# Output projection and first MLP product by one Strassen level, in one stream of 36 weight groups

**Profiler page.** How to read it: one execution, slowest core, us unless ns; L and a number is a source line. 1 busy time by engine, 2 the same in 40 slices (tenths; PEclk the granted TensorE clock), 3 DMA queues, 4 the chain that set the end, 5 groups by cost and what they waited for, 6 DMA issues and landing times.

```text
span 1108.7 us, 23843 instructions
## 1 busy us (share of the span) xinstructions
PE 1079.5 (97%) x9693; PEld 1013.1 (91%) x9693; DVE 705.1 (64%) x1211; ACT 393.6 (36%) x754; POOL 633.7 (57%) x687
## 2 busy tenths in 40 slices
PE   9999999999899999999999999999999999999995
PEld 7977999988788888878899999999999999999995
DVE  7973787975766786772255335675477457745786
ACT  6342334533334333333411123332244124313453
POOL 7832466651322366433366665678578767866783
PEclk9999999999999999999999999999999999999998
DMA  7453542310101412222142223221331133203122
GB/s 256 103 88 54 94 112 71 111 46 3 41 4 44 145 51 56 77 77 77 49 153 76 76 77 105 76 87 57 104 87 57 58 114 94 77 30 114 48 77 95
DMA packets 48209, 89.29 MB, mean 81 GB/s; under 512 B 6600, under 2 KB 11088, under 8 KB 47920
## 3 DMA queue, kind: packets, MB, share of 16 engines
q1 hardware_dynamic: 43504, 77.88, 23.1%
q10 hardware_dynamic: 4608, 10.04, 4.5%
HBM read 80.06 MB, written 7.83 MB: 79 GB/s over the span
## 4 chain that ended last, share of the span: by engine, by line
PE 75%; DVE 18%; ACT 2%; issue 2%; POOL 1%; DMA 1%; SPq 0%; DVEq 0%; ACTq 0%; POOLq 0%
PE acc L797 20%; PE acc L798 13%; PE acc L1452 7%; PE wk L1452 7%; PE wk L797 6%; PE wk L798 4%; PE wk L957 3%; DVE hid_lo L2495 2%; DVE score L2136 1%; DVE max L2130 1%; PE acc L1007 1%; DVE invs L2278 1%; PE acc L1032 1%; DVE xT L2073 1%; PE wk L1336 1%
## 5 line engine op out<-in xcount | busy, mean ns | idle before, releaser
L683 POOL TENSOR_TENSOR w_lo<-w_raw,w_hi 128x512 fp32r<-128x512 f32 x178 | 246.3, 1384 | 14.8
L680 POOL TENSOR_TENSOR w_hi<-w_raw,ones_w 128x32 fp32r<-128x32 f32 x178 | 58.2, 327 | 324.7 <-PE acc L798 252.7
L797 PE MATMUL acc<-h_hi,w_hi 128*128 128x384 f32 x420 | 149.7, 357 | 1.1 <-ACT gt L1815 0.6
L797 PE MATMUL acc<-h_lo,w_hi 128*128 128x384 f32 x420 | 142.3, 339 | 0.0
L797 PE MATMUL acc<-h_hi,w_lo 128*128 128x384 f32 x420 | 142.3, 339 | 0.0
L681 POOL TENSOR_SCALAR w_hi<-w_raw 128x480 fp32r<-128x480 f32 x178 | 122.7, 689 | 0.1
L798 PE MATMUL acc<-h_hi,w_hi 128*128 128x256 f32 x420 | 117.8, 280 | 0.0
L798 PE MATMUL acc<-h_lo,w_hi 128*128 128x256 f32 x420 | 117.7, 280 | 0.0
L798 PE MATMUL acc<-h_hi,w_lo 128*128 128x256 f32 x420 | 117.6, 280 | 0.0
L797 PEld LDWEIGHTS acc<-h_hi,w_hi 128*128 128x128 f32 x420 | 79.3, 189 | 8.9 <-issue 4.8
L761 POOL TENSOR_TENSOR p_lo<-w_sum,p_hi 128x512 fp32r<-128x512 f32 x44 | 66.4, 1513 | 29.1 <-ACT p_hi L1982 29.1
(11 more groups left out here) (464 smaller groups left out, 3119.1 us busy)
## 6 DMA issues: line engine op xcount, KB each, us to landing
w_raw<-w SPq DMA_DIRECT2D x178, 256.0 KB, 2.6
w_block<-w SPq DMA_DIRECT2D x64, 256.0 KB, 2.9
line_scratch<-line ACTq DMA_DIRECT2D x8, 384.0 KB
xT<-xT SPq DMA_DIRECT2D x4, 640.0 KB, 6.6
x<-xT ACTq DMA_DIRECT2D x1, 2560.0 KB, 8.8
bias_p<-line_scratch SPq DMA_DIRECT2D x8, 256.0 KB, 4.4
kc<-k_cache SPq DMA_DIRECT2D x8, 256.0 KB, 2.6
vc<-v_cache SPq DMA_DIRECT2D x8, 256.0 KB, 2.6
```

Of the source, the lines that this page charges most:

```text
L680: nc.gpsimd.tensor_tensor(hi[:, s, 0:LEAD], w_raw[:, r, 0:LEAD], ones_w[:], ALU.mult).then_inc(w_high, 1)
L683: nc.gpsimd.tensor_tensor(lo[:, s, :], w_raw[:, r, :], hi[:, s, :].bitcast(F32), ALU.subtract).then_inc(w_split, 1)
L797: mm(out[:, 0:CUT], w_, x_[:, k0 + b, 0:CUT], start=go, stop=end)
```

**Timings so far.**

| | before |
|---|---|
| time, median of 3 runs (lowest to highest) | 1110.12 us (1109.28 to 1110.49) |
| span of the profiled execution | 1108.7 us |
| busy: TensorE, its weight loads | 1079.5 us (97%), 1013.1 us (91%) |
| busy: VectorE, ScalarE, GpSimd | 705.1, 393.6, 633.7 us |
| window 600 to 650 us: TensorE, VectorE, ScalarE, GpSimd | 50.00, 18.88, 9.11, 31.12 us |
| window 750 to 800 us: the same | 50.00, 24.70, 12.29, 34.59 us |
| window 1000 to 1050 us: the same | 50.00, 33.97, 18.44, 34.56 us |
| DMA, mean over the span | 81 GB/s |

**Reference program.**

```python
mixed = jax.nn.sigmoid(ga) * z_a + jax.nn.sigmoid(gb) * z_b
x = x + mixed @ p['w_out']
h2 = rms_norm(x, p['norm2_g'])
x = x + jnp.square(jax.nn.relu(h2 @ p['w_ff1'])) @ p['w_ff2']
...
y = rms_norm(x, norm_f_g)
```

**Modification.** The output projection and the first MLP product are cut into Strassen groups too: 4 groups for the projection, 16 for the first MLP product, 16 for the second, `END` = 36 in all, of seven products with 12 matmuls of 320 columns. All take their weight blocks through one stream of slots. The order of the seven products and the banks that they add into are new, so that each group has seven adds and uses three of four PSUM banks; the fourth banks hold the block sums S1 and S2 and a copy of A21. VectorE makes two of the seven low parts of a group and GpSimd five. The merged tiles and the second norm's tiles are kept as the seven Strassen operands. The hidden tiles stay raw on chip until later steps of the stream, set out in tables by group and product, scale, square, sum and split them; the last four groups' tiles of the first product are scaled in groups 25 to 28. The upper half of `x1` is parked in DRAM after the second norm and comes back when the second MLP product has begun.

```diff
...
-RAWS = 4
 PRODUCTS = 7
 SLOTS = 5
...
+RAWS = 4
...
+PAIRS = FF2 - FF1
 A11, A12, A21, A22, S1, S2, S3, S4 = range(8)
-B11, T1, B21, B22, T2, T4, T3 = range(7)
-FACTORS = ((A11, B11, 0, True), (S1, T1, 1, True), (A12, B21, 2, True), (S2, T2, 0, False), (A22, T4, 3, True),
-           (S3, T3, 0, False), (S4, B22, 1, False))
-def ring_unit(quarter, i):
...
+SCALE_AT = {7 + i: i for i in range(12)} | {25 + i: 12 + i for i in range(4)}
+SUM_ORDER = (N_T1, N_T3, N_T2, N_T4)
+SUM_AT = {(16, 6): (0, N_T1), (17, 6): (0, N_T3), (19, 0): (0, N_T2), (19, 1): (0, N_T4),
+          (21, 0): (1, N_T1), (21, 3): (1, N_T3), (22, 0): (1, N_T2), (22, 3): (1, N_T4),
+          (25, 3): (2, N_T1), (25, 6): (2, N_T3), (26, 3): (2, N_T2), (26, 6): (2, N_T4),
+          (29, 0): (3, N_T1), (29, 3): (3, N_T3), (30, 0): (3, N_T2), (30, 3): (3, N_T4)}
+HIGH_AT = ({(19, n): (0, n) for n in range(PRODUCTS)} | {(23, n): (1, n) for n in range(PRODUCTS)}
+           | {(25, 0): (2, N_B21), (25, 1): (2, N_B22), (26, 0): (2, N_T3), (27, 0): (2, N_B11), (27, 1): (2, N_T1),
+              (27, 2): (2, N_T2), (27, 3): (2, N_T4)}
+           | {(29, 0): (3, N_B11), (29, 1): (3, N_B21), (29, 2): (3, N_B22), (29, 4): (3, N_T1), (29, 6): (3, N_T3),
+              (30, 4): (3, N_T2), (30, 6): (3, N_T4)})
+REST_AT = {(19, 2): (0, N_B11), (19, 3): (0, N_T1), (19, 6): (0, N_T2), (20, 0): (0, N_T3), (20, 1): (0, N_T4),
+           (23, 1): (1, N_B11), (23, 3): (1, N_T1), (23, 6): (1, N_T2), (24, 0): (1, N_T3), (24, 1): (1, N_T4),
+           (27, 1): (2, N_B11), (27, 3): (2, N_T1), (27, 6): (2, N_T2), (28, 0): (2, N_T3), (28, 1): (2, N_T4),
+           (29, 6): (3, N_B11), (30, 6): (3, N_T1), (31, 0): (3, N_T2), (31, 3): (3, N_T3), (31, 6): (3, N_T4)}
+POOL_REST_AT = {(20, 0): (0, N_B21), (20, 4): (0, N_B22), (24, 0): (1, N_B21), (24, 4): (1, N_B22),
+                (27, 4): (2, N_B21), (27, 6): (2, N_B22), (31, 0): (3, N_B21), (31, 4): (3, N_B22)}
...
+        def factor(G, a):
+            if a == A22 and G % 2 == 0:
+                return a22_even[:]
+            if a < RAWS:
+                return w_raw[:, RAW_SLOT[a], :]
+            if a in (S1, S2) and G == 0:
+                return first_sum[:, a - S1, :]
+            return {S1: acc[:, 1, 512:1024], S2: wk[:, 3, :], S3: w_sum[:, 0, :], S4: w_sum[:, 1, :]}[a]
+        def summed(G, a):
+            return 4 * G + {S1: 1, S3: 2, S2: 3, S4: 4}[a]
+        def bank(G, n):
+            if G % 2:
+                return wk[:, n, 0:HT]
...
+            for G in range(1, END):
+                sp.wait_ge(w_summed, summed(G - 1, S3))
+                load_block(G, A21)
+                if G == 1:
+                    sp.wait_ge(w_split, U_OUT - 1)
+                else:
+                    sp.wait_ge(pool_low, pool_count(G - 2, 6))
+                load_block(G, A22)
+                sp.wait_ge(w_summed, summed(G - 1, S2))
+                sp.wait_ge(pool_low, pool_count(G - 1, 0))
+                load_block(G, A11)
+                if G == FF1 + 4:
+                    sp.wait_ge(sq_ready, 2 * KD)
+                    sp.dma_start(x1_saves, x1[:, 4:, :]).then_inc(x1_in, 16)
+                if G == FF2 + 1:
+                    sp.wait_ge(x1_in, 32)
+                    sp.wait_ge(p_used, product(FF2 - 1, 3) + 1)
+                    sp.dma_start(x1_late[:], x1_saves).then_inc(x1_in, 16)
+                sp.wait_ge(w_summed, summed(G - 1, S4))
+                sp.wait_ge(pool_low, pool_count(G - 1, 3))
+                load_block(G, A12)
...
+            def product_rest(G, n):
+                hi, lo = product_halves(product(G, n))
+                pool.wait_ge(p_high, product(G, n) + 1)
+                nc.gpsimd.tensor_tensor(lo, factor(G, FACTOR[n]), hi.bitcast(F32), ALU.subtract).then_inc(pool_low, 1)
+            def hidden_rest(quarter, n):
+                pool.wait_ge(op_high, PARTS_F + turn_in(HIGH_AT, quarter, n))
+                pool.wait_ge(op_summed, SUMS_F + 4 * quarter + 4)
+                nc.gpsimd.tensor_tensor(hid_lo[quarter][n][:], hid_raw[quarter][n][:], hid_hi[quarter][n][:].bitcast(F32),
+                                        ALU.subtract).then_inc(hid_rest_p, 1)
...
+            def bank_wait(G, n):
                 if n == 0:
...
+                    if G < 2:
+                        pe.wait_ge(branch_read, 2 * (KD - 1 + G) + SEED)
+                    elif FF1 <= G - 2 < FF2:
+                        pe.wait_ge(act_read, 4 * (G - 2 - FF1) + 4)
+                        pe.wait_ge(dve_read, 3 * (G - 2 - FF1) + 3)
                     else:
...
+                        pe.wait_ge(out_read, added(G - 2) + 7)
+                if G == FF1 + 2 and n == 3:
+                    pe.wait_ge(rms_read, 3)
+                if FF1 <= G < FF2:
+                    if n in (2, 4, 5):
+                        pe.wait_ge(act_read, 4 * (G - FF1) + {2: 1, 4: 3, 5: 2}[n])
+                    elif n == 6:
+                        pe.wait_ge(dve_read, 3 * (G - FF1) + 2)
+                elif n in (2, 4, 5, 6):
+                    pe.wait_ge(out_read, added(G) + {2: 1, 4: 3, 5: 2, 6: 5}[n])
+            def multiply(G, n):
+                hi, lo = product_halves(product(G, n))
+                bank_wait(G, n)
+                if G and n in (1, 2):
+                    pe.wait_ge(dve_low, dve_count(G, n))
+                else:
+                    pe.wait_ge(pool_low, pool_count(G, n))
+                for b in range(4):
+                    operand_wait(G, n, b)
+                    x_hi, x_lo = halves_of(G, n, b)
+                    for m, (w_, x_) in enumerate(((hi, x_hi), (hi, x_lo), (lo, x_hi))):
+                        done = mm(bank(G, BANK[n]), w_[:, b * P:(b + 1) * P], x_, start=FIRST[n] and b == 0 and m == 0,
+                                  stop=b == 3 and m == 2, skip_group_check=True)
                 done.then_inc(p_used, 1)
...
+            for G in range(END):
+                for n in range(PRODUCTS):
+                    multiply(G, n)
+                if G == FF1 + 1:
...
+            def hidden_copy(G, n):
+                i = G - FF1
+                quarter, j = divmod(i, 4)
+                if i == 12 and n == 0:
+                    act.wait_ge(x1_in, 32)
+                dst = hid_raw[quarter][{0: N_B11, 1: N_B22, 2: N_T3, 6: N_B21}[n]]
+                A(dst[:, j, :], bank(G, BANK[n]), ACT.Copy).then_inc(act_read, 1)
...
+            def hidden_high(quarter, n):
+                act.wait_ge(p_used, operand_free(quarter, n))
+                if n in SUM_ORDER:
+                    act.wait_ge(op_summed, SUMS_F + 4 * quarter + SUM_ORDER.index(n) + 1)
+                else:
+                    act.wait_ge(hid_sq, 16 * quarter + 16)
+                high(hid_hi[quarter][n][:], hid_raw[quarter][n][:], op_high)
...
+            for G in range(END):
+                for n in range(PRODUCTS):
+                    act.wait_ge(p_used, product(G, n) + 1)
+                    if FF1 <= G < FF2 and n in (0, 1, 2, 6):
+                        hidden_copy(G, n)
+                    if product(G, n) + SLOTS < product(END, 0):
+                        product_high(*divmod(product(G, n) + SLOTS, PRODUCTS))
+                    if n == 1 and G + 1 < END:
+                        if G == 0:
+                            act.wait_ge(branch_read, 2 * KD + SEED)
+                        else:
+                            act.wait_ge(dve_low, dve_count(G, 2))
+                            act.wait_ge(w_summed, summed(G, S4))
+                        act.wait_ge(block_in[A21], 16 * (G + 3))
...
+            def block_sum(G, a):
+                x, y, op = {S1: (A21, A22, ALU.add), S2: (S1, A11, ALU.subtract), S3: (A11, A21, ALU.subtract),
+                            S4: (A12, S2, ALU.subtract)}[a]
+                for r in (x, y):
+                    if r == A21 and G:
+                        dve.wait_ge(w_staged, G)
+                    elif r < RAWS:
+                        dve.wait_ge(block_in[r], 16 * (G + 2))
+                    else:
+                        dve.wait_ge(w_summed, summed(G, r))
+                if a == S2:
+                    dve.wait_ge(w_summed, summed(G, S3))
+                if G and a in (S3, S4):
+                    dve.wait_ge(pool_low, pool_count(G - 1, FACTOR.index(a)))
+                of = [wk[:, 3, :] if r == A21 and G else factor(G, r) for r in (x, y)]
+                V.tensor_tensor(factor(G, a), of[0], of[1], op).then_inc(w_summed, 1)
+            def product_rest(G, n):
+                hi, lo = product_halves(product(G, n))
+                dve.wait_ge(p_high, product(G, n) + 1)
+                V.tensor_tensor(lo, factor(G, FACTOR[n]), hi.bitcast(F32), ALU.subtract).then_inc(dve_low, 1)
...
+            def add_out(G, n):
+                g = G if G < FF1 else (G - FF2) % 4
+                second = n in (1, 4, 6)
+                c = g + 4 * second if G < FF1 else 2 * g + second
+                half = n in (1, 2, 4, 5)
+                if n == 0:
```

(112 more changed lines are left out.)

638 lines of the change are left out of this document (352 added, 286 removed).

**Estimate beforehand.** The prediction took TensorE to set the time from the output projection to the end: 1110 - 35 us saved + 12 us given back = 1087 us. It predicted 1086 us, range 1075 to 1101.

**Effect.** The edit cost 1.8% of the run time.

The changed kernel took 1129.61 us (median of 4 runs, 1127.56 to 1129.91) against 1109.7 us (1108.27 to 1110.49) of the kernel before on the same chip: ratio 1.0176, 95% interval 1.0161 to 1.019. It is 20 us slower, where 1086 us was forecast. The profiled execution has a span of 1128.1 us.

A forecast was written before the change was run, and what follows sets the result against it.

The forecast's parts named there:

- an eighth of its work in the two products is worth 35 us: Output projection and first MLP product, 282 us together on TensorE: seven of eight Strassen products save an eighth, 35 us.
- the 12 of the forecast: Time given back by VectorE's lag and the seams, entered as 12 us in the sum for the whole kernel.
- The projection costs its 49 us, and only its seam up to a few us more: Output projection, plain 56 us: saves an eighth; its seam and groups 19 to 24 may cost 2 to 4 us.
- A scaling of 320 columns takes some 0.65 us, 1280 columns some 2: VectorE's MLP tile work beside the second product: scalings some 0.65 us; 1280-column operations 1.5 us alone, some 2 beside GpSimd.
- Groups 25 to 31 lose 10 us: Second MLP product: VectorE needs 14 to 16 us in groups lasting 12.3, some 10 us too much in seven groups.
- the seams 2 to 4: Branch to projection, and groups 19 to 24 with ScalarE's seven large copies: may cost 2 to 4 us more.
- The strongest way to the slower side: Second product: VectorE always meets GpSimd, every group 15 us or more, kernel about 1118 us; chance of slower 0.05.

**Why the prediction was wrong.**

The kernel became 20 us slower, 1129.6 for 1109.7 us, where 1086 us was forecast. **The main cause is that VectorE, which had gained work on the path, runs its instructions with two SBUF inputs one after the other with GpSimd's instead of beside them.** It falls behind and frees TensorE's banks late. With GpSimd's weight remainders cut from 512 to 32 columns (from the second group on), and VectorE's instructions as they were, the kernel took 1098.4 us, 31 us less; VectorE's scaling of 320 columns fell from 1224 to 582 ns. In the changed kernel's trace, all 30 of VectorE's 320-column instructions with two SBUF inputs that began during a GpSimd instruction and are listed singly ended 0.34 to 0.36 us behind it. A smaller cause goes with it: some of GpSimd's weight remainders themselves came late, and TensorE waited 6.5 us for them.

- *TensorE bounds the kernel, and an eighth of its work in the two products is worth 35 us.* Right. The last group takes 12.32 us for 84 matmuls, TensorE's busy time fell by 26 us although some of its matmuls ran at the lower clock, and the three stages, 484 us before, would have come to 443.5 without waits (37 us less in the output projection and the first MLP product, 3 in the second product, which took 200 us before). In the changed kernel they took 504.8: 61 us were given back, not the 12 of the forecast.
- *The projection costs its 49 us, and only its seam up to a few us more.* This step failed, by leaving VectorE's work there out of the sum. It took 69.7 us, 20 more than 49 and 13 more than the plain projection. VectorE was busy for 61.9 of 70 us: seven adds, four block sums and two weight remainders in each group, and from the second group on eleven sums and remainders of 320 columns for the second norm's operands. TensorE waited 9.1 us in its first group, where the last merged tile needs four sums and four remainders, and four times some 1.5 to 1.7 us. The 9.1 us are mostly not GpSimd's doing: they stood when its remainders were halved (9.2 us). With the two adds and one remainder put ahead in VectorE's order, they became 4.7. The other 10 us of the stage's loss went when GpSimd's remainders were cut to 32 columns (60.1 us).
- *A scaling of 320 columns takes some 0.65 us, 1280 columns some 2.* The first was mis-sized by a factor of two: 1224 ns, 74.9 us in all. The forecast stretched an instruction by the ratio seen before (0.62 for 0.48 us). But 0.62 was the mean of 28 instructions of 0.48 to 0.49 us and four of 1.57 to 1.58: few met GpSimd there, and those that did paid in full. What is added is the rest of one GpSimd instruction, which takes 1.3 us and up, whatever the length of VectorE's own: a short instruction suffers most. With GpSimd's 512-column instructions halved, the median scaling went from 1493 to 1024 ns and the kernel to 1124.5 us. The 1280-column remainders were sized right (1979 ns).
- *Groups 25 to 31 lose 10 us, the seams 2 to 4.* The place was right, the size not: the second product lost 30.7 us. The 10 us did not follow from their own terms either: 14 to 16 us in seven groups of 12.3 would be 12 to 26 us too much, and some 12 with the scalings counted in four groups only. Without the 64 scalings the kernel took 1114.3 us and the second product 212 us, so 16 us hang on the 16 scalings in groups 25 to 28. There TensorE waited 2.2, 7.9 and 4.1 us. The 6.5 us for GpSimd's late remainders fell into groups 20, 24 and 31, where GpSimd also had 1280-column subtractions of 3.45 us; the forecast had no such term. With these subtractions moved to VectorE they went, and VectorE's lateness took their place (1118.3 us, for 1116.3 without the move).
- *The strongest way to the slower side: every group at 15 us, 1118 us.* The mechanism was named, and given too little weight. Its price for the second product, 43 us, was above the 30.7 us that were lost there; the kernel still came out slower than 1118 us, because nothing was set against the projection (20.4 us lost) and the first product (10.2).
- *Missing altogether: the clock.* Behind the 9.1 us wait TensorE's granted clock was 0.85 over 20 us, around the 7.9 us one 0.78 and then 0.87, and matmuls there started every 0.27 us for 0.147. The recorded waits in the projection and the second product sum to 15.2 and 22.5 us; the losses are 20.4 and 30.7. The difference is 5 and 8 us. By the spacing in the trace, matmuls that started 0.2 to 0.4 us behind the one before cost 3.9 and 6.0 us more than at 0.147, so it is mostly this.
- *The parked half of `x1`* did not hold the kernel in a way that the trace shows: no wait of VectorE was put down to a transfer between 880 and 1114 us. The parking was not undone in a run of its own.

A version with the same products under the time of before exists. The scale of the second norm is folded into `x1`, the 1280-column remainders are VectorE's, the adds stand earlier at the first seam, one merge input stays in PSUM, and GpSimd's remainders are halved: 1099.5 us, 0.9912 of the kernel before (0.9895 to 0.9929). Its stages take 62.6, 203.1 and 208.1 us; the projection is still slower than the plain one (56.3 us). A plain projection ahead of the two Strassen products was not tried.

**What to carry to other kernels.**

When TensorE's work is cut, add up per stage what the other engines must do in the shorter time, in every stage, the first and shortest too. Count VectorE's instructions with two SBUF inputs and GpSimd's as one queue: where they meet, their times add. Moving work from one to the other may then give nothing: two block sums given to GpSimd brought 1132.0 us for 1129.6, the 1280-column remainders given to VectorE 1118.3 for 1116.3; only with GpSimd's other instructions halved was the second move worth 14 us. Keep one input in PSUM where it is possible, make VectorE's instructions with two SBUF inputs few and long, and GpSimd's short, as long as they do not cost it too much time: halves gave 1099.5 us, quarters 1102.7.

**What was not expected of the hardware.**

- The wait is by instruction, not by column: the same 320 columns took 0.48 us alone, up to 1.59 beside GpSimd's 512-column instructions, and about 1.02 beside its 256-column ones.
- An input in PSUM takes VectorE out of it altogether: 95 instructions of 320 columns that overlapped GpSimd's took 0.55 us at most, the adds kept 482 ns on average and the 512-column sums 676 ns in the same stretch, and a 640-column merge went from up to 1597 ns to 822 at most.
- A GpSimd subtraction of 512 columns took 1.3 us when it ran alone; quarters of 128 took 0.52 to 0.63 us on average (waits for VectorE included).
